# Neighbourhood attention: the softmax division moved to GpSimd, the output computed already turned

**Profile.** How to read it: one execution, slowest core, us unless ns; L and a number is a source line. 1 busy time by engine, 2 the same in 40 slices (tenths; PEclk the granted TensorE clock), 3 DMA queues, 4 the chain that set the end, 5 groups by cost and what they waited for, 6 DMA issues and landing times.

```text
span 1500.1 us, 20639 instructions
## 1 busy us (share of the span) xinstructions
PE 1401.1 (93%) x7712; PEld 1167.5 (78%) x7712; DVE 1212.6 (81%) x1479; ACT 867.5 (58%) x1222; POOL 109.4 (7%) x115
## 2 busy tenths in 40 slices
PE   3999999999999999999998999999999999999992
PEld 2878778887778777998877787888888888888781
DVE  7979658796586647989877437899999999999895
ACT  2535545455454545344335646688787788787772
POOL 1000000000010000000000005011011010010101
PEclk8999999999999999999999998999999999999996
DMA  9946525465266614777883128899999999997872
GB/s 396 368 170 257 221 88 189 187 266 226 100 248 242 258 65 169 280 284 307 320 343 113 57 72 328 335 395 375 377 388 375 377 380 389 395 373 308 322 294 99
DMA packets 61551, 402.75 MB, mean 268 GB/s; under 512 B 6534, under 2 KB 9734, under 8 KB 15116
## 3 DMA queue, kind: packets, MB, share of 16 engines
q1 hardware_dynamic: 52560, 379.45, 65.3%
q10 hardware_dynamic: 7020, 15.17, 2.8%
q0 software_dynamic: 1872, 6.82, 1.3%
HBM read 392.49 MB, written 8.91 MB: 268 GB/s over the span
## 4 chain that ended last, share of the span: by engine, by line
PE 67%; DVE 21%; ACT 6%; DMA 3%; issue 3%; POOL 0%; ACTq 0%; DVEq 0%; POOLq 0%; SPq 0%
PE PS L910 18%; PE PS L912 18%; PE PS L911 18%; DVE w_lo L2374 9%; DVE acc L2392 3%; DMA raw<-in_ws 2%; ACT w_hi L1747 2%; PE PS L1085 1%; PE PS L1105 1%; DVE h_lo L2433 1%; PE PS L1094 1%; PE PS L991 1%; PE PS L922 1%; PE PS L1386 1%; DVE w_lo_gates L2374 1%
## 5 line engine op out<-in xcount | busy, mean ns | idle before, releaser
L2374 DVE TENSOR_TENSOR w_lo<-raw,w_hi 128x2048 fp32r<-128x2048 f32 x231 | 534.3, 2313 | 40.0 <-ACT w_hi L1747 30.9
L1747 ACT ACTIVATE w_hi<-raw 128x2048 fp32r<-128x2048 f32 x231 | 438.2, 1915 | 129.2 <-DMA raw<-in_ws 80.1
L910 PE MATMUL PS<-w_hi,h_hi 128*128 128x512 f32 (+2 forms) x812 | 329.0, 405 | 8.4 <-DVE w_lo L2374 3.3
L912 PE MATMUL PS<-w_hi,h_lo 128*128 128x512 f32 (+2 forms) x812 | 315.7, 389 | 0.0
L911 PE MATMUL PS<-w_lo,h_hi 128*128 128x512 f32 (+2 forms) x684 | 264.6, 387 | 0.0
L910 PE MATMUL PS<-h_hi,w_hi 128*128 128x256 f32 x776 | 227.8, 294 | 4.7 <-DVE w_lo L2374 1.3
L912 PE MATMUL PS<-h_hi,w_lo 128*128 128x256 f32 x776 | 219.4, 283 | 0.0
L911 PE MATMUL PS<-h_lo,w_hi 128*128 128x256 f32 x776 | 219.4, 283 | 0.0
L2392 DVE SCALAR_TENSOR_TENSOR acc<-raw,cs,acc 128x512 f32<-128x512 f32 x252 | 189.5, 752 | 8.9
L910 PEld LDWEIGHTS PS<-w_hi,h_hi 128*128 128x128 f32 x812 | 153.5, 189 | 51.6 <-issue 10.2
L912 PEld LDWEIGHTS PS<-w_hi,h_lo 128*128 128x128 f32 x812 | 153.3, 189 | 31.9
(11 more groups left out here) (342 smaller groups left out, 1877.2 us busy)
## 6 DMA issues: line engine op xcount, KB each, us to landing
raw<-in_ws SPq DMA_DIRECT2D x303, 1024.0 KB, 6.7
raw_rows<-in_ws SPq DMA_DIRECT2D x28, 1024.0 KB, 6.5
raw_gates<-in_ws SPq DMA_DIRECT2D x28, 1024.0 KB, 6.7
y_rows<-ysb ACTq DMA_DIRECT2D x10, 512.0 KB, 7.4
rp<-in_rp ACTq DMA_DIRECT2D x8, 384.0 KB, 6.0
ckb<-in_ck ACTq DMA_DIRECT2D x2, 1024.0 KB, 7.6
y_rows<-ones ACTq DMA_DIRECT2D x3, 512.0 KB, 5.2
x<-in_x SPq DMA_DIRECT2D x1, 1024.0 KB, 13.3
```

The source lines that it names most:

```text
L910: t.matmul(out, lhs[0], rhs[0], start=start, stop=False, skip_group_check=True)
L912: return t.matmul(out, lhs[1], rhs[0], start=False, stop=stop, skip_group_check=True)
L1747: a.activation(wh[:, SPL_AT[e.phase][i], :], raws[r], ACT.Copy).then_inc(*e.inc("hi"))
L2374: v.tensor_tensor(wls[r], raws[r], wh[:, s, :].bitcast(F32), ALU.subtract).then_inc(*e.inc("raw_used"))
```

**Timings so far.**

| what | value |
|---|---|
| device time, median of 3 (lowest, highest) | 1501.42 us (1498.94, 1501.54) |
| profiled execution: device time, span | 1502.12 us, 1500.1 us |
| busy: PE, DVE, ACT, POOL | 93%, 81%, 58%, 7% |
| granted TensorE clock, mean | 0.977 |
| end of the low part of the last group (DVE) | 562.18 us |
| turns of the probabilities, start, pairs 11 to 15 | 537.33, 540.91, 544.48, 548.44, 552.54 us |
| logits half (DVE, 128x256), mean | 421 ns x28 |
| output turn, starts (PE, four transposes each) | 523.17, 536.89, 547.16, 560.30 us |
| `finish`: reciprocal, scaling (DVE) | 202 ns, 691 ns, x4 each |

**Reference program.**

```
def _neighborhood_attention(h, w_qkv, rpb, w_o):
    qkv = (h @ w_qkv).reshape(B, rows, GRID_W, 3, NA_HEADS, NA_HEAD_DIM)
    q = qkv[:, :, :, 0] * (NA_HEAD_DIM ** -0.5)
    ...
    s = jnp.einsum('bqhd,bkqjhd->bhqkj', q_r, k_g) + bias      # windows of 4 x 16 keys
    p = jax.nn.softmax(s.reshape(B, NA_HEADS, GRID_W, kh * kw), axis=-1)
    o = jnp.einsum('bhqkj,bkqjhd->bqhd', p, v_g)
    ...
    return o @ w_o
```

**Patch.** The values become the stationary operand, each head of a pair writing its own half of the output partitions, and the turned probabilities stream past them: the output comes out features on partitions, and `turn_o` and `finish` go. The row sums are inverted by GpSimd (power -1), which also multiplies each half of a pair's probabilities before TensorE turns them. The first group is copied from PSUM to `nao` by VectorE; the others are split straight from PSUM, and the next group's values wait until that is done.

```diff
@@ gpsimd, after the two memsets of nakz
+            for i, u in enumerate(NAPAIRS):
+                pool.wait_ge(*e.at("probs", 2 * (i + 1)))
+                c = u["group"] * 8 + 2 * (u["pair"] % 4)
+                g.tensor_tensor(rinv(c, c + 2), st[:, 96 + c:98 + c], spare[:, 0:2], ALU.pow).then_inc(*e.inc("shares"))
+                pool.wait_ge(*e.last("shares"))
+                pool.sem_inc(settled)
+                for k in range(2):
+                    part = lgp[:, i % 3, k * S:(k + 1) * S]
+                    ins = g.tensor_scalar(part, part, rinv(c + k, c + k + 1), None, ALU.mult)
+                ins.then_inc(*e.inc("weighed"))
@@ tensor
                 def turn_probs(i):
-                    pe.wait_ge(*e.at("probs", 2 * (i + 1)))
+                    pe.wait_ge(*e.at("weighed", i + 1))
@@
-                        pe.wait_ge(*e.at("o_used", u["group"]))
-                    for a in range(2):
-                        h = 2 * (u["pair"] % 4) + a
-                        for c in range(2):
-                            last = t.matmul(PS[:, PS_O, h * HD:(h + 1) * HD],
-                                            ptn[:, i % 2, (2 * a + c) * P:(2 * a + c + 1) * P], u["v"][a][c],
+                        pe.wait_ge(*(e.at("o_kept", 1) if u["group"] == 1 else e.at("h", 4 + u["group"])))
+                    j = u["pair"] % 4
+                    for c in range(2):
+                        for a in range(2):
+                            last = t.matmul(PS[a * HD:(a + 1) * HD, PS_O, j * P:(j + 1) * P], u["v"][a][c],
+                                            ptn[:, i % 2, (2 * a + c) * P:(2 * a + c + 1) * P],
                                             start=c == 0, stop=c == 1)
                     last.then_inc(*e.inc("pv"))
-
-                def turn_o(g, bank):
-                    pe.wait_ge(*e.at("o_used", g + 1))
-                    for q in range(4):
-                        last = t.transpose(PS[:, bank, q * P:(q + 1) * P], nao[:, g % 2, q * P:(q + 1) * P], ident)
-                    last.then_inc(*e.inc("turned"))
@@ scalar: before exp(i + 1) in ticks 9 and 13; group 0 in tick 8; group 3 at the end
-                def hi_part(n, half, m, bank):
-                    act.wait_ge(*e.at("turned", 4 + n))
+                def hi_part(g):
+                    act.wait_ge(*e.at("pv", 4 * (g + 1)))
                     act.wait_ge(*e.at("split_used", 12))
+                    if g == 0:
+                        act.wait_ge(*e.at("o_kept", 1))
+                    src = nao[:] if g == 0 else PS[:, PS_O, :]
@@ vector: keep_first in tick 5, lo_part in ticks 8, 9, 13 and at the end
-                def finish(g):
-                    u = NAPAIRS[4 * g]
-                    dve.wait_ge(*e.at("probs", 8 * g + 8))
-                    link(v.reciprocal(rinv(0, 8), st[:, 96 + 8 * g:104 + 8 * g]))
-                    dve.wait_ge(*e.at("pv", 4 * g + 4))
-                    if g >= 2:
-
-                        dve.wait_ge(*e.at("turned", 3 + g))
-                    o = PS[:, PS_O, :].rearrange("p (h d) -> p h d", h=8)
-                    v.tensor_tensor(nao[:, u["m"], :].rearrange("p (h d) -> p h d", h=8), o, bc(rinv(0, 8)),
-                                    ALU.mult).then_inc(*e.inc("o_used"))
+                def keep_first():
+                    dve.wait_ge(*e.at("pv", 4))
+                    v.tensor_copy(nao[:], PS[:, PS_O, :]).then_inc(*e.inc("o_kept"))
```

More of the change, by code:

```diff
@@ L282 @@
     "downs_done": {"end": 1},
-    "dve": {"pre": 26, "lay0": 94, "lay1": 82, "na": 47, "ffn": 101, "mla": 29, "rt": 10, "go": 23, "moe0": 11, "moe1": 7, "moe2": 7, "moe3": 7, "moe4": 7, "moe5": 7, "moe6": 7, "moe7": 7, "more": 7},
+    "dve": {"pre": 26, "lay0": 94, "lay1": 82, "na": 43, "ffn": 101, "mla": 29, "rt": 10, "go": 23, "moe0": 11, "moe1": 7, "moe2": 7, "moe3": 7, "moe4": 7, "moe5": 7, "moe6": 7, "moe7": 7, "more": 7},
     "dve_end": {"end": 22},
@@ L303 @@
     "mean_x": {"lay0": 2, "lay1": 3, "na": 3, "ffn": 3, "mla": 3},
-    "o_used": {"lay": 6, "na": 4, "mla": 4},
+    "o_used": {"lay": 6, "mla": 4},
+    "o_kept": {"na": 1},
+    "shares": {"na": 16},
+    "weighed": {"na": 16},
     "out_half": {"ffn": 1},
@@ L341 @@
     "tokens": {"go": 1},
-    "turned": {"lay": 8, "na": 8, "ffn": 4, "mla": 8},
+    "turned": {"lay": 8, "na": 4, "ffn": 4, "mla": 8},
     "v_sum": {"mla": 1},
@@ L530, in build @@
         nav = take("nav", [P, MT, D])
-        nao = take("nao", [P, MT, 512])
+        nao = take("nao", [P, 512])
         xn_n = nc.alloc_sbuf_tensor_at("xn_n", [P, MT, D], F32, offset=nakz_at + 4 * 2 * S * 4)
@@ L823, in _ @@
                 for _ in range(n):
-                    g.memset(spare[:], 0.0).then_inc(*e.inc(name))
+                    g.memset(spare[:], -1.0).then_inc(*e.inc(name))
                     pool.wait_ge(*e.at(name, e.own[name]))
@@ L1474, in neighbourhood @@
                         scores(i + 1)
[L1475 to L1481, removed]
                     if i in NA_ADA:
                         ada(NA_ADA[i])
[L1484 to L1489, removed]
                     if i >= 3 and NAPAIRS[i - 2]["first"]:
@@ L1504, in neighbourhood @@
                         values(i - 1)
-                next(out)
-                turn_o(3, 5)
                 for _ in out:
@@ L2159, in copy_pt @@
                     a.activation(ptn[:, i % 2, :], PS[:, PS_PT, :], ACT.Copy).then_inc(*e.inc("pt"))
-                def hi_part(n, half, m, bank):
-                    act.wait_ge(*e.at("turned", 4 + n))
+                def hi_part(g):
+                    act.wait_ge(*e.at("pv", 4 * (g + 1)))
                     act.wait_ge(*e.at("split_used", 12))
+                    if g == 0:
+                        act.wait_ge(*e.at("o_kept", 1))
+                    src = nao[:] if g == 0 else PS[:, PS_O, :]
+                    half, m = g // 2, g % 2
                     a.activation(hh[:, 4 * half:4 * half + 4, m * P:(m + 1) * P],
-                                 PS[:, bank, :].rearrange("p (k s) -> p k s", k=4), ACT.Copy).then_inc(*e.inc("h_hi"))
+                                 src.rearrange("p (k s) -> p k s", k=4), ACT.Copy).then_inc(*e.inc("h_hi"))
                 hi_to(5)
@@ L2176, in neighbourhood @@
                 for i in range(NA_TICKS):
+                    if i in (9, 13):
+                        hi_part((i - 5) // 4)
                     if i + 1 < NA_PAIRS:
@@ L2190, in neighbourhood @@
                     if i == 8:
[L2191 to L2195, removed]
+                        hi_part(0)
                     hi_to(min(na_steps_before(i) + LEAD, 15) if i < 14 else 16)
-                hi_part(4, 1, 1, 5)
+                hi_part(3)
             neighbourhood()
@@ L2942, in logits, with lo_part @@
                         dve.wait_ge(*e.last("logits"))
-                def finish(g):
-                    u = NAPAIRS[4 * g]
-                    dve.wait_ge(*e.at("probs", 8 * g + 8))
-                    link(v.reciprocal(rinv(0, 8), st[:, 96 + 8 * g:104 + 8 * g]))
-                    dve.wait_ge(*e.at("pv", 4 * g + 4))
-                    if g >= 2:
-                        dve.wait_ge(*e.at("turned", 3 + g))
-                    o = PS[:, PS_O, :].rearrange("p (h d) -> p h d", h=8)
-                    v.tensor_tensor(nao[:, u["m"], :].rearrange("p (h d) -> p h d", h=8), o, bc(rinv(0, 8)),
-                                    ALU.mult).then_inc(*e.inc("o_used"))
-                    dve.wait_ge(*e.last("o_used"))
-                def lo_part(n, half, m, bank):
-                    dve.wait_ge(*e.at("h_hi", 4 + n))
+                def keep_first():
+                    dve.wait_ge(*e.at("pv", 4))
+                    v.tensor_copy(nao[:], PS[:, PS_O, :]).then_inc(*e.inc("o_kept"))
+                    dve.wait_ge(*e.last("o_kept"))
+                def lo_part(g):
+                    half, m = g // 2, g % 2
+                    dve.wait_ge(*e.at("h_hi", 5 + g))
                     cols = (slice(None), slice(4 * half, 4 * half + 4), slice(m * P, (m + 1) * P))
-                    v.tensor_tensor(hl[cols], PS[:, bank, :].rearrange("p (k s) -> p k s", k=4),
+                    src = nao[:] if g == 0 else PS[:, PS_O, :]
+                    v.tensor_tensor(hl[cols], src.rearrange("p (k s) -> p k s", k=4),
                                     hh[cols].bitcast(F32), ALU.subtract).then_inc(*e.inc("h"))
@@ L2968, in neighbourhood @@
                         logits(i + 1)
-                    if i >= 5 and i % 4 == 1:
-                        finish((i - 5) // 4)
+                    if i == 5:
+                        keep_first()
+                    if i in (9, 13):
+                        lo_part((i - 5) // 4)
                     if i == 8:
[L2972 to L2976, removed]
+                        lo_part(0)
                     split_to(min(na_steps_before(i) + LEAD, 15) if i < 14 else 16)
-                finish(3)
-                lo_part(4, 1, 1, 5)
+                lo_part(3)
```

**Effect.** Run time stayed within half a per cent, up by 0.47%.

| | before | after |
|---|---|---|
| device time, median (lowest, highest) of 20 runs | 1499.92 us (1493.46, 1502.38) | 1505.34 us (1500.88, 1510.21) |
| ratio to before, 95% interval | | 1.0047 (1.0037, 1.0057) |
| span of the profiled execution | 1500.1 us | 1505.3 us |
| GpSimd busy in the span | 109.4 us | 153.6 us |

The changed kernel is slower by 0.47%, some 7 us (the medians are 5.4 us apart, the means of the 20 runs 6.7). Forecast were 1500.8 us and no change.

A forecast was written before the change was run, and what follows sets the result against it. It took the neighbourhood block's late pair ticks as bound by TensorE. Terms +3.5 - 0.9 + 0.5 - 1.8 - 1.3 summed to 0.0, with about 0.6 more saved by another output turn; forecast 1500.8 us, range 1495.5 to 1505.5.

The forecast's parts named there:

- the output turns: Neighbourhood block: two turns of the output removed in the late ticks save 0.9 us, another near 523 us about 0.6.
- In the early ticks, 6.5 us apart, GpSimd hides: Early pair ticks of the neighbourhood block: GpSimd's division hides within the 6.5 us between ticks, with no cost in the sum.
- Around the eighth pair GpSimd costs 0.5 us: Around 523 us the exponential of pair 8 is late, so GpSimd costs perhaps 0.5 us more.
- Half of GpSimd's overrun shows in the late ticks, 3.5 us in some five of them: Late ticks: GpSimd overruns the slack by 1 to 1.7 us; about half shows, 0.7 us each, about 3.5 us added.
- GpSimd takes 2.7 to 3.6 us a pair: GpSimd's power and two 128x256 halves, 0.9 to 1.4 us each, take 2.7 to 3.6 us a pair with semaphores.
- slack of 1.8 us: Late ticks: of 3.6 us left between scores and next turn, logits and exponentials take about 1.8, leaving about 1.8.
- The end gets 1.8 us shorter: Block's end, last values to last low part: without VectorE's scaling and the turn, 3.3 us gets 1.8 us shorter.
- The column halves run side by side, one chance in two, 0.84 to 0.43 us a pair: Values matmuls: if both column halves run side by side, 0.84 us a pair becomes about 0.43; even chance, worth 1.3 us.

**Why the prediction was wrong.**

The main cause: GpSimd's division, 2.75 us a pair, stands between each exponential and the pair's turn (the four transposes of its probabilities), and TensorE waited for it nine times, 12.6 us in all. With GpSimd's work left out the kernel took 0.9964 times the time before (interval 0.9949 to 0.9980); with it, 1.0047 (1.0037 to 1.0057). With the same GpSimd work done on a tile that nobody reads it took 0.9969. So the wait costs the time, not the work.

The forecast balanced a cost of GpSimd against the gains of the rest of the change. In the profiled executions the block, from its first exponential to its last low part on VectorE, took 93.9 us before, 99.95 after, and 89.1 where nobody waits for GpSimd. So the rest gained 4.8 us, near the 0.9 + 1.8 + 1.3 + 0.6 = 4.6 forecast for the output turns, the end and the values. GpSimd's link cost 10.9, where the forecast had 3.5 + 0.5 = 4.0: 5.3 up to the turn of pair 4, 2.2 from there to that of pair 8, 3.4 from there to that of pair 15.

- **"In the early ticks, 6.5 us apart, GpSimd hides": this step failed.** It was put at nothing and cost 5.3 us, most of it at the first pair. The slack was read from the distance between turns. But the first pair has no tick behind it: only one piece of matmuls stood between the scores and its turn, which before started 1.47 us after the first exponential. TensorE now idled for 2.36 us and the turn came 2.5 us later. That idle time then lowered the granted clock to 0.50, the 1.2 GHz level, and the way to the second turn took 8.05 us instead of 6.50. With matmuls put into that wait it took 6.50 again. Pairs 1 and 2 did hide GpSimd; pair 3 waited 1.02 us, as its logits came behind a 2.3 us piece of VectorE's other work. With GpSimd left out for the first pair alone, the turn of pair 4 came 4.1 us earlier and the ratio was 1.0015. With three pieces of other matmuls ahead of the first turn, all of the computation kept, the block took 4.1 us less and the ratio fell to 1.0016.
- **Around the eighth pair GpSimd costs 0.5 us: too small, it cost 2.3.** TensorE waited 2.64 us for it there. With GpSimd left out from pair 8 on, the way from the turn of pair 4 to that of pair 8 took 25.44 us instead of 27.71. That this stretch grew by only 0.67 us over the kernel before (27.04 us) looks like the forecast by luck: the rest of the change gave back 1.5 in it (25.56 us where nobody waits for GpSimd), 1.1 of it matmul time that is gone (24.27 us busy before, 23.21 there).
- **Half of GpSimd's overrun shows in the late ticks, 3.5 us in some five of them: right.** With GpSimd left out for pairs 8 to 15 the stretch from turn 8 to turn 15 took 27.96 us instead of 31.37, 3.4 less, and the ratio was 1.0012. TensorE's waits for GpSimd in it, 1.15 + 1.82 + 1.16 + 1.36 = 5.5 us, came at every second tick or so; with GpSimd left out it waited 2.1 us for other engines. The gain meant to pay for this was small: from 28.72 us before to 27.96, as 1.5 of these 2.1 us are waits for low parts that the kernel before did not have.
- **GpSimd takes 2.7 to 3.6 us a pair: right**, 2.75, at times 3.3 beside other work. A 128x256 multiplication took 1003 ns, within the estimated 0.9 to 1.4 us. Over a slack of 1.8 us that is an overrun of 0.9 to 1.8, near the 1 to 1.7 written.
- **The end gets 1.8 us shorter: right**, 3.3 us became 1.4. (3.3 less the two terms named, 0.6 and 0.7, is 2.0.)
- **The column halves run side by side, one chance in two, 0.84 to 0.43 us a pair: they do, for less.** In the trace matmuls of the two halves start 7 ns apart, and such couples follow each other after 0.11 us, as single matmuls did before; only the first couple stands alone for 0.16 and the last for 0.2, so a pair of heads took 0.59. The first matmul behind them also took 0.43 us on the chain, against 0.28 before. From turn to turn in the early ticks 0.11 us was left of the gain (6.38 instead of 6.49), by an estimate 1.7 us over sixteen pairs, where 1.3 was put in the sum.

The forecast summed to nothing but the 0.6 us of one output turn. The block showed +5.0 early, +0.7 in the middle, +2.65 late and -2.25 at the end, 6.0 us. The kernel before lost up to 1.6 us of its late part to a lower clock in that one execution (an estimate), so part of the 4.8 us gained is that execution's. The timed runs say 0.47%, 7 us, with an interval of 5.5 to 8.5, which holds the 6.0. The median of 1505.34 us lies just inside the range to 1505.5, but the rise is clear of the 0.2% that was called no change.

The page "TensorE: Matmul & The Clock Gate" of the Trainium skill, section "What's actually happening", says that TensorE's default is the throttled state and that activity lifts it. The trace agrees: 0.50 behind the first pair's wait of 2.36 us, and 1.00 where matmuls filled it.

**What to carry to other kernels.**

A new link in a software pipeline is paid where the pipeline has least slack, and here that was its first element, which has no earlier work to hide behind, and the tick whose exponential already came late. Count the slack of the first tick and of each tick that differs from the rest by itself, not from the period, and have independent matmuls ready ahead of the first consumer: moving two pieces took back 4.1 us here. Where nobody waited for it GpSimd's work was nearly free here (0.9969 against 0.9964 without it); on the way from one engine to the next, whatever exceeds the slack is paid.

**What the runs showed of the hardware.**

- The granted clock did not follow the length of a wait alone. Behind a wait of 2.36 us at the first pair it fell to 0.50, and behind one of 2.26 us in the kernel before to 0.58 (523.66 to 527.37 us). Behind 2.64 us at the turn of pair 8 it stayed at 1.00. The kernel with pair 0 left undivided waited 2.62 us at pair 8 and did see it fall, to 0.55. Nearly the same instructions can thus meet either level, and one profiled stretch can carry some 1.5 us of it.
- GpSimd multiplied 128x256 elements by a scalar a partition in 1003 ns, 3.9 ns a column; VectorE's 128x512 multiplication by such a scalar took 488 ns, 0.95 ns a column (both with what an instruction costs at any size). The Trainium skill, "GPSIMD Engine Reference", section "Engine selection", calls one-input work roughly line-rate on GpSimd; the measurement decides, a factor of 4 by these rows.
- VectorE instructions that read two SBUF tiles slowed beside GpSimd: the 128x2048 subtraction from 2292 to 2345 ns, the 128x512 multiply-add from 752 to 789 in the changed kernel. The logits, which read one SBUF tile and one in PSUM, stayed at 421. The Trainium skill, "GPSIMD Engine Reference", section "Specifications", says that GpSimd shares its SBUF interfaces with VectorE and contends with instructions of two SBUF inputs; the trace agrees, at 2 to 5% in the mean.
- Two matmuls of 64 output columns each, sent to different halves of the output partitions, ran side by side: they started 7 ns apart, and the next two 0.11 us later. With 0.16 us for the first two and 0.2 behind the last two, eight passes of 128 columns took 0.59 us, against 0.84 for eight passes of 64 columns at the full width before.
